# One Trainium2 kernel, 8 cores: the delta rule's key tiles, its triangular inverse and the loads of the later weight panels, reordered

## The edit

All four key tiles are derived at once into "kbg" ("kb" goes), transposed features have two buffers, and the latent and output-gate products come in four parts between the steps of the key tiles. Gates of the first branch come after the last key tile; those of the second, in two halves, in the first pass of the inverse, as do the query products. GpSimd's mask products ("offd", "upper") go: ScalarE writes only the wanted blocks of each product into two cleared buffers ("ysb16", "ysb32"). GpSimd's work on key and value scales and head norms waits for "xblk_ready". The blocks for the triangular solve and the DRAM layouts pair two heads, so that a row of 2x16 values is contiguous. Rotary keys are turned once for all heads before the norm, and the key gain is applied in the copy to "kT". Panel "w_ukv" changes places with "w_gb1"; panel "w_ya" and all behind it are loaded after the last transition product. Engine by engine in the order of the file, cut to the core (the first lines are masks and panels; then SyncE, TensorE, ScalarE, VectorE, GpSimd):

```diff
     m["causal64"] = j >= r
     m["neg64"] = np.where(j >= r, 0.0, NEG)
-    for b in (16, 32):
-        m[f"level{b}"] = near(2 * b) & ~near(b) & (j > r)
+    m["odd16"] = (p // 16 % 2 == 1) & (j >= 0)
     m["block16"] = np.where(near(BL) & (j > r), -1.0, 0.0)
     m["expand16"] = near(BL)
...
-          ("w_gb1", KD, W8, "gates_mm", 2), ("w_ukv", KVL // P, 2 * W8, "mproj_mm", TT),
+          ("w_ukv", KVL // P, 2 * W8, "mproj_mm", TT), ("w_gb1", KD, W8, "gates_mm", 2),
           ("w_uq", QL // P, H * QK, "mproj_mm", TT + 1), ("w_ya", KD, W8, "y_mm", 1), ("w_yb", KD, W8, "y_mm", 2),
           ("w_o0", KD, W8, "o_mm", 1)]
...
+                if name == "w_ya":
+                    sp.wait_ge(s["trans_mm"], TT)
...
                             sp.dma_start(dst, src).then_inc(s["small_loaded"], 16)
-                if n == PAN["w_uq"]:
+                if n == PAN["w_gb1"]:
 
...
                     for t in range(TT):
-                        sp.dma_start(xrow[:, t, :, :], x_d[:, tile(t), :].rearrange("h r i -> r h i")).then_inc(s["xrow_loaded"], 16)
+                        sp.dma_start(xrow[:, t, :, :].rearrange("p (a b) i -> p a (b i)", b=2),
+                                     x_d[:, tile(t), :, :].rearrange("a r b i -> r a (b i)")).then_inc(s["xrow_loaded"], 16)
                     sp.wait_ge(s["xrow_loaded"], 16 * TT)
...
-                if t == 0:
-                    pe.wait_ge(s["gsum_exp"], 1)
-                    gates(0, 2)
-                if t == 1:
-                    for m in range(KVB, NB):
-                        to_tokens(m)
-            queries_by_feature()
-            pe.wait_ge(s["gT_taken"], 2 * TT + 2)
...
-            last.then_inc(s["gqk_mm"], 1)
+            keys_by_feature(1)
+            decay_rows(1)
+            key_products(0)
+            latents_and_gate(4, 6)
+            decay_rows(2)
+            keys_by_feature(2)
+            key_products(1)
+            latents_and_gate(6, KD)
+            decay_rows(3)
+            keys_by_feature(3)
+            key_products(2)
+            key_products(3)
+            pe.wait_ge(s["gT_taken"], 2 * TT)
+            gates(0, 5, xg[:, :, own], 0, KD)
+
+            def query_products():
+                queries_by_feature()
+                pe.wait_ge(s["gT_taken"], 2 * TT + 2)
...
                 for t in tiles:
-                    pe.wait_ge(s["off16_ready"], t + 1)
-                    chunk_products(4 + t % 2, offd[:, t], inv[:, t]).then_inc(s["y16_mm"], 1)
+                    chunk_products(4 + t % 2, upper[:, t], inv[:, t]).then_inc(s["y16_mm"], 1)
+                if not p:
+                    query_products()
...
+                    chunk_products(b, invT[:, t], ysb16[:, t % 2])
+                    chunk_products(b + 1, ysb16[:, t % 2], invT[:, t]).then_inc(s["u16_mm"], 1)
...
                     chunk_products(4 + t % 2, upper[:, t], inv[:, t]).then_inc(s["y32_mm"], 1)
                 if p:
                     scan_step(3)
+                else:
+                    pe.wait_ge(s["gqk_taken"], 1)
+                    gates(1, 0, xown, 0, KD // 2)
...
-                    chunk_products((6, 2)[t % 2], invT[:, t], ysb[:, t % 2]).then_inc(s["u32_mm"], 1)
+                    chunk_products((6, 2)[t % 2], invT[:, t], ysb32[:, t % 2]).then_inc(s["u32_mm"], 1)
+                if not p:
+                    gates(1, 0, xown, KD // 2, KD)
...
                     last.then_inc(s["z_mm"], 1)
+                if not p:
+                    query_vectors()
...
+            A(junk[OWN_ROWS, 0:QL], cq[OWN_ROWS, :], ACT.Square, accum_out=lss[OWN_ROWS, TT:TT + 1]).then_inc(s["lsq_ready"], 1)
+            take_features(3)
+            decay_exp(3)
+            act.wait_ge(s["lrs_ready"], 1)
+            for i in range(TT):
+                ckv = back[:, i, 2 * H:2 * H + KVL]
+                A(ckv, ckv, ACT.Copy, scale=lrs[:, i:i + 1])
+            A(cq[OWN_ROWS, :], cq[OWN_ROWS, :], ACT.Copy, scale=lrs[OWN_ROWS, TT:]).then_inc(s["latent_ready"], 1)
+            store_blocks(2)
+            store_blocks(3)
 
             act.wait_ge(s["lblk_stored"], 16 * TT)
...
-                    A(ysb[:, t % 2, :, :], heads8(4 + t % 2), ACT.Copy).then_inc(s["y16_taken"], 1)
+                    act.wait_ge(s["ysb_cleared"], 1)
+                    for q in range(4):
+                        r, c0 = slice(q * 32, (q + 1) * 32), q % 2 * 32
+                        last = A(ysb16[r, t % 2, :, c0:c0 + BL], heads8(4 + t % 2)[r, :, c0:c0 + BL], ACT.Copy, scale=M["odd16"][r, 0:1])
+                    last.then_inc(s["y16_taken"], 1)
+                if not p:
+                    for i, o in enumerate((tq, qgT)):
+                        act.wait_ge(s["gT_mm"], 2 * TT + i + 1)
+                        A(o[:, :, :], heads4(i), ACT.Copy).then_inc(s["gT_taken"], 1)
+                    head_squares(2)
+                    head_squares(3)
...
-                    A(ysb[:, t % 2, :, :], heads8(4 + t % 2), ACT.Copy).then_inc(s["y32_taken"], 1)
+                    for c in range(2):
+                        r = slice(c * CH + 32, (c + 1) * CH)
+                        last = A(ysb32[r, t % 2, :, 0:32], heads8(4 + t % 2)[r, :, 0:32], ACT.Copy)
+                    last.then_inc(s["y32_taken"], 1)
...
+                if not p:
+                    sigmoid_gates(1)
+                    act.wait_ge(s["mproj_mm"], TT + 1)
...
-            derive(0)
-            derive(1)
+            for t in range(TT):
+                derive(t)
+            conv(KVB)
+            conv(KVB + 1)
             dve.wait_ge(s["gsum_exp"], 2)
             tt(fl(gtmp[5][:, :, :]), gsum[:, 1, :], gsum[:, 0, :], ALU.subtract).then_inc(s["ekd_in"], 1)
             decays(0)
+            decays(1)
+            conv(KVB + 2)
+            conv(KVB + 3)
             for t in range(TT):
-                if t < LT:
-                    decays(t + 1)
                 uppers(t)
                 if t < LT - 1:
-                    derive(t + 2)
-                if t == 0:
-                    conv(KVB + 2)
-                    conv(KVB + 3)
+                    decays(t + 2)
                 if t == 1:
-                    for m in range(KVB, NB):
-                        copy_tokens(m)
-                    query_norms()
-                if t == LT - 1:
-                    derive_queries()
+                    rotate_keys()
+                if t == 2:
...
             for i in range(1, BL):
-                link(tt(tblk[:, :, 0:i, 0:i], xblk[:, :, 0:i, 0:i].rearrange("p b j c -> p b c j"), bc(lblk[:, :, 0:i, i], i, 2), ALU.mult))
-                last = V.reduce_sum(xblk[:, :, i, 0:i], tblk[:, :, 0:i, 0:i], AX.X)
+                link(tt(tblk[:, :, 0:i, 0:i], xblk[:, 0:i, :, 0:i].rearrange("p j b c -> p b c j"),
+                        bc(lblk[:, 0:i, :, i].rearrange("p j b -> p b j"), i, 2), ALU.mult))
+                last = V.reduce_sum(xblk[:, i, :, 0:i], tblk[:, :, 0:i, 0:i], AX.X)
                 if i < BL - 1:
                     link(last)
             last.then_inc(s["xblk_ready"], 1)
+            for m in range(KVB, NB):
+                copy_tokens(m)
+            query_norms()
+            for par in range(2):
...
                 if not p:
-                    for t in range(TT):
-                        expand(t)
-                if p:
-                    squares(TT)
-                    head_vectors(LT)
-                else:
-                    squares(1)
+                    expand(0)
+                    expand(1)
+                    derive_queries()
+                    expand(2)
+                    expand(3)
...
                     new_state(3)
+                    squares(TT)
                 else:
-                    head_vectors(0)
+                    dve.wait_ge(s["gqk_mm"], 1)
+                    decayed(attnT[:, :, :], OWN_ROWS, 0, LT).then_inc(s["gqk_taken"], 1)
                     squares(2)
+                    squares(3)
...
+            pool.wait_ge(s["gT_taken"], 2 * TT)
+            pool.wait_ge(s["grow_mm"], TT)
+            pool.wait_ge(s["xblk_ready"], 1)
+            G.memset(ysb16[:, :, :, :], 0.0)
+            G.memset(ysb32[:, :, :, :], 0.0).then_inc(s["ysb_cleared"], 1)
+            norm_power(TT)
...
-            pool.wait_ge(s["gnormed"], TT)
-            for t in range(TT):
-                G.tensor_tensor(offd[:, t, :, :], upper[:, t, :, :], bc(M["level16"], H, 1), ALU.mult).then_inc(s["off16_ready"], 1)
-            pool.wait_ge(s["off16_ready"], TT)
-            for t in range(TT):
-                G.tensor_tensor(upper[:, t, :, :], upper[:, t, :, :], bc(M["level32"], H, 1), ALU.mult).then_inc(s["off32_ready"], 1)
...
+            key_scales(0)
+            key_scales(1)
+            head_norm(0)
+            product_scales(0)
+            product_scales(1)
+            head_norm(1)
+            key_scales(2)
+            key_scales(3)
+            x, u = hq[:, :, :], TT
+            pool.wait_ge(s["mproj_taken"], TT + 1)
```

(77 more changed lines are left out.)

271 lines of the change are left out of this document (120 added, 151 removed).

## What the kernel has to compute

```python
def gated_delta_rule(q, k, v, g, beta):
    ...
    gc = jnp.cumsum(g, axis=-1)
    idx = jnp.arange(CHUNK)
    strict = idx[:, None] > idx[None, :]
    causal = idx[:, None] >= idx[None, :]
    decay = jnp.exp(jnp.where(causal, gc[..., :, None] - gc[..., None, :], -jnp.inf))

    kb = k * beta[..., None]
    lower = jnp.where(strict, jnp.einsum("bhncd,bhnsd->bhncs", kb, k) * decay, 0.0)
    eye = jnp.eye(CHUNK, dtype=f32)
    t_inv = lax.linalg.triangular_solve(eye + lower, jnp.broadcast_to(eye, lower.shape),
                                        left_side=True, lower=True)
    u = jnp.einsum("bhncs,bhnsd->bhncd", t_inv, v * beta[..., None])
    w = jnp.einsum("bhncs,bhnsd->bhncd", t_inv, kb * jnp.exp(gc)[..., None])
    attn = jnp.einsum("bhncd,bhnsd->bhncs", q, k) * decay
    qg = q * jnp.exp(gc)[..., None]
    kdec = k * jnp.exp(gc[..., -1:] - gc)[..., None]
    ...
    def step(state, xs):
        u_c, w_c, a_c, qg_c, kd_c, gl_c = xs
        v_new = u_c - jnp.einsum("bhcd,bhde->bhce", w_c, state)
        o = jnp.einsum("bhcd,bhde->bhce", qg_c, state) + jnp.einsum("bhcs,bhse->bhce", a_c, v_new)
        state = state * gl_c[..., None, None] + jnp.einsum("bhcd,bhce->bhde", kd_c, v_new)
        return state, o
    ...

def reference(x, positions, norm1_g, w_in, conv_w, a_log, dt_bias, gdn_norm_g, w_gdn_out,
    ...
    split_points = np.cumsum(IN_SPLITS)[:-1].tolist()
    for l in range(DEPTH):
        h = rms_norm(x, norm1_g[l])
        proj = h @ w_in[l]
        qkv, z, b_raw, a_raw, cq, ckv, k_rot, gates = jnp.split(proj, split_points, axis=-1)

        qkv = jax.nn.silu(causal_depthwise_conv(qkv, conv_w[l]))
        gq, gk, gv = jnp.split(qkv, [GDN_QK_W, 2 * GDN_QK_W], axis=-1)
        gq = l2_norm(gq.reshape(b, s, GDN_HEADS, GDN_DK)) * (GDN_DK ** -0.5)
        gk = l2_norm(gk.reshape(b, s, GDN_HEADS, GDN_DK))
        gv = gv.reshape(b, s, GDN_HEADS, GDN_DV)
        beta = jax.nn.sigmoid(b_raw.astype(jnp.float32))
        log_decay = -jnp.exp(a_log[l].astype(jnp.float32)) * jax.nn.softplus(
            a_raw.astype(jnp.float32) + dt_bias[l].astype(jnp.float32))
        o_a = gated_delta_rule(gq, gk, gv, log_decay, beta).astype(x.dtype)
        o_a = rms_norm(o_a, gdn_norm_g[l]) * jax.nn.silu(z.reshape(b, s, GDN_HEADS, GDN_DV))
        y_a = o_a.reshape(b, s, GDN_V_W) @ w_gdn_out[l]

        mq = (rms_norm(cq, cq_norm_g[l]) @ w_uq[l]).reshape(b, s, MLA_HEADS, MLA_QK)
        kv = (rms_norm(ckv, ckv_norm_g[l]) @ w_ukv[l]).reshape(b, s, MLA_HEADS, MLA_NOPE + MLA_V)
        k_nope, mv = kv[..., :MLA_NOPE], kv[..., MLA_NOPE:]
        k_rot_h = jnp.broadcast_to(k_rot[:, :, None, :], (b, s, MLA_HEADS, MLA_ROPE))
        mk = jnp.concatenate([k_nope, k_rot_h], axis=-1)
        mq = rms_norm(mq, q_norm_g[l])
        mk = rms_norm(mk, k_norm_g[l])
        mq = jnp.concatenate([mq[..., :MLA_NOPE], rope(mq[..., MLA_NOPE:], positions)], axis=-1)
        mk = jnp.concatenate([mk[..., :MLA_NOPE], rope(mk[..., MLA_NOPE:], positions)], axis=-1)
        y_b = chunk_causal_attention(mq, mk, mv) @ w_mla_out[l]

        g_a, g_b = jnp.split(gates, 2, axis=-1)
        merged = jax.nn.sigmoid(g_a) * y_a + jax.nn.sigmoid(g_b) * y_b
        x = x + merged @ w_o[l]

        h2 = rms_norm(x, norm2_g[l])
        x = x + peer_ffn(h2, w_pq[l], sub_keys[l], u_tab[l], v_tab[l])
    return x
```

## Baseline

| what | us |
|---|---|
| median of 3 runs (lowest to highest) | 506.56 (503.22 to 512.89) |
| the profiled execution | 506.89 |
| its span on core 0, the slowest | 505.1 |
| spans of the 8 cores | 492.7 to 505.1 |
| TensorE busy (share of the span) | 326.3 (65%) |
| VectorE busy | 271.0 (54%) |
| GpSimd busy | 218.9 (43%) |
| ScalarE busy | 93.5 (19%) |

### Its profile

One profiled execution on the slowest core, in us unless ns is written; L12 is line 12 of the kernel. 1 busy time (PEld: TensorE's weight loads), 2 busy tenths in 40 slices (PEclk: granted clock), 3 DMA queues, 4 the chain that ended last, 5 costly groups with the idle time before them and its releaser, 6 DMA issues.

```text
span 505.1 us, 6556 instructions; the slowest of 8 cores (492.7 to 505.1 us)
## 1 busy us (share of the span) xinstructions
PE 326.3 (65%) x2579; PEld 169.6 (34%) x2579; DVE 271.0 (54%) x651; ACT 93.5 (19%) x174; POOL 218.9 (43%) x188
## 2 busy tenths in 40 slices
PE   2999999869389387797999810007720583027675
PEld 1445467634244187794545500001100110001110
DVE  0604796936989236658214998688577304650000
ACT  1303114442833112246211202000100000000000
POOL 0000000644194555703000587887578665765620
PEclk9999999998889878999988865556865587559889
DMA  7954030784712285008448499999999999999991
GB/s 152 336 177 183 0 125 2 253 262 163 254 27 94 42 285 219 4 3 311 170 166 334 128 335 294 325 298 318 326 338 328 309 334 332 322 319 332 326 322 56
DMA packets 35023, 112.42 MB, mean 223 GB/s; under 512 B 12848, under 2 KB 12848, under 8 KB 32176
## 3 DMA queue, kind: packets, MB, share of 16 engines
q0 software_dynamic: 18432, 67.12, 40.8%
q1 hardware_dynamic: 12256, 44.36, 25.9%
q10 hardware_dynamic: 4304, 0.52, 0.7%
HBM read 111.20 MB, written 0.79 MB: 222 GB/s over the span
## 4 chain that ended last, share of the span: by engine, by line
PE 39%; DMA 27%; DVE 16%; issue 10%; POOL 5%; ACT 2%; SPq 1%; POOLq 0%; DVEq 0%
DMA ring<-in_v_tab,rows_u 15%; DMA ring<-in_u_tab,rows_u 9%; PE ps L418 6%; PE ps L429 5%; PE ps L859 5%; PE ps L648 4%; DVE ring L1467 3%; PE ps L446 3%; DVE tblk L1265 3%; POOL ring L1582 3%; PE ps L802 2%; PE ps L489 2%; PE ps L767 1%; PE ps L472 1%; DMA wring<-in_w_k 1%
## 5 line engine op out<-in xcount | busy, mean ns | idle before, releaser
L859 PE MATMUL ps<-ring,lw 128*64 128x512 f32 x256 | 81.6, 743 | 116.6 <-DMA ring<-in_v_tab,rows_u 108.6
L1467 DVE SCALAR_TENSOR_TENSOR ring<-ring,h 128x1024 f32<-128x1024 f32 x64 | 77.5, 1224 | 48.5 <-DMA ring<-in_u_tab,rows_u 45.9
L1582 POOL DMA_INDIRECT ring<-in_u_tab,rows_u x64 | 76.1, 1189 | 37.6 <-issue 18.0
L1582 POOL DMA_INDIRECT ring<-in_v_tab,rows_u x64 | 68.9, 1077 | 34.9 <-issue 18.4
L859 PEld LDWEIGHTS ps<-ring,lw 128*64 128x64 f32 x256 | 16.3, 158 | 181.4 <-issue 124.7
L418 PE MATMUL ps<-xg,wring 128*128 128x512 f32 x64 | 29.2, 618 | 9.3 <-DVE xg L1079 9.3
L1504 POOL TENSOR_TENSOR rn<-ms,half_neg 128x8 f32<-128x8 f32 x5 | 8.2, 1657 | 54.1 <-DVE ms L1150 47.1
L429 PE MATMUL ps<-xg,wring 128*128 128x512 f32 x64 | 28.1, 595 | 0.0
L1499 DVE TENSOR_TENSOR yo<-x,ps 128x512 f32<-128x512 f32 x1 | 0.7, 686 | 49.4 <-PE ps L859 49.4
L418 PEld LDWEIGHTS ps<-xg,wring 128*128 128x128 f32 x64 | 12.7, 200 | 25.0 <-issue 15.7
L1504 POOL TENSOR_TENSOR rs<-var,half_neg 128x4 f32<-128x4 f32 x1 | 1.0, 1048 | 41.1 <-DVE var L1112 41.1
(11 more groups left out here) (336 smaller groups left out, 632.2 us busy)
## 6 DMA issues: line engine op xcount, KB each, us to landing
wring<-in_w_pq SPq DMA_DIRECT2D x3, 2048.0 KB, 8.5
wring<-in_w_ga SPq DMA_DIRECT2D x2, 2048.0 KB, 9.8
wring<-in_w_gb SPq DMA_DIRECT2D x2, 2048.0 KB, 13.2
wring<-in_w_y SPq DMA_DIRECT2D x4, 1024.0 KB, 11.4
xT<-in_x SPq DMA_DIRECT2D x8, 256.0 KB, 7.2
wring<-in_w_k SPq DMA_DIRECT2D x8, 256.0 KB, 8.5
wring<-in_w_v SPq DMA_DIRECT2D x1, 2048.0 KB, 16.3
wring<-in_w_q SPq DMA_DIRECT2D x1, 2048.0 KB, 10.4
```

The costliest lines, as they stand in the source:

```text
L859: last = pe.matmul(ps[n * OWN:(n + 1) * OWN, 2, :], lw[:, v // PK % 2, v % PK, :], ring[:, g % RING, n * 512:(n + 1) * 512], start=v == 0, ...
L1467: stt(r, r, 1.0, h2[:, :], ALU.mult, ALU.mult, accum_out=dots[:, n:n + 1]).then_inc(s["dot_done"], 1)
L1582: G.indirect_dma_start(out=ring[:, g % RING, :], out_offset=None, in_=table, in_offset=bass.IndirectOffsetOnAxis(ap=rows_u[:, n:n + 1], ax ...
```

## On the chip

New time over old: 1.0255, so slower.

The changed kernel took 518.95 us (median of 4 runs, 517.32 to 527.04) where the kernel before took 505.86: a ratio of 1.0255, with a 95% interval of 1.0186 to 1.0325. It is slower by 13 us.

A forecast was written before the change was run, and what follows sets the result against it. The prediction took a serial chain between 95 and 240 us as the place of effect: 9 us left at the recurrence's end, less 1 us of new panel waiting, sum minus 8 us, giving 498.5 us, range 487 to 507.

The forecast's parts named there:

- The solve shrinks from 18.9 to 12.5 us: Triangular solve: with GpSimd silent its 15 steps take an estimated 12.5 us instead of 18.9, a gain of 6.5 us.
- The last block row is stored 13 us earlier: Key tiles: VectorE runs them nearly back to back without the 8.37 us gate product; last store 13 us earlier.
- the solve, behind the first gate's product and the latents' transposes, starts 9 us earlier: Start of triangular solve: gate product and latents' transposes now stand ahead of it, so it starts only 9 us earlier.
- the inverse starts 17 us earlier: Start of the inverse: 17 us earlier, from the earlier solve start, shorter solve and shorter way back through DRAM.
- the way back through DRAM: Between solve and inverse: 5.46 us for the rows, now with half the pieces; a gain of 1.5 us.
- The moved products stretch the first pass by 8 us: First pass of the inverse: second gate product, formerly hidden beside the solve, and query products lengthen it by 8 us.
- the query panel costs 2: Query panel: its load waits for the second gate, which gives back 2 us.
- The second pass gains 2 us from head norms out of its way: Second pass of the inverse: 2 us gained because head norms are out of its way.
- One us of new waiting for the late panels: Behind the recurrence: 6 MB more to load in a stretch that moved 225 GB/s; 1 us of new waiting expected.
- the strongest way to the other side: Before output projection: late panels at 225 GB/s, 9.8 MB taking 43 us where 30 are free; about 509 us. Slower: 0.07.

## Afterwards

### Why the prediction was wrong

The prediction was 498.5 us, 8 us faster; measured were 518.95, 13 us slower.

The main cause is the place of the second gate's products. They were put in two halves of 3.6 us into the first pass of the inverse, on the path, and the load of the query panel waits for them. With this product back ahead of the inverse, and nothing else altered but what hangs on it, the ratio to the kernel before fell from 1.0255 (1.0186 to 1.0325) to 1.0044 (1.0006 to 1.0082): the first pass from 26.9 to 22.1 us, and the second, which no longer waits for the query panel, from 34.8 to 29.0. The same step was seen a second time, with the latent products in one piece on both sides: the passes fell from 27.0 and 33.9 to 22.0 and 29.4 us, and the time from 512.8 and 514.55 us (the two lower of four runs) to a median of 504.33.

Two more causes are smaller. The latents in parts delay a gate panel; with the gate ahead and the latents whole as well, the ratio fell on from 1.0044 to 0.9956, about 4.5 us. The late panels alone, added to the kernel before, cost 6.4 us (506.55 to 512.97). But taken out of the changed kernel alone they gave back next to nothing (1.0255 to 1.0238): the loads then ran beside the second pass, which grew from 34.8 to 40.0 us. So these prices can't simply be added. With all three kinds of panel wait taken out and the gate left in the pass the ratio was 1.0103, and the first pass 26.8 us: panels alone don't explain the loss.

Step by step:

- *The solve shrinks from 18.9 to 12.5 us, because GpSimd is silent.* Right: 12.6 us, with the step on 2 elements at 0.17 us instead of 0.98. The Trainium skill has a rule that fits, in "SBUF — State Buffer", section "SBUF: two separate sides": VectorE and GpSimd share a pair of ports, and of a VectorE operation with two SBUF inputs and a GpSimd operation that reads SBUF, the one that starts first holds the pair for its whole instruction while the other is blocked. The trace agrees with it: the slow products are those that began while GpSimd ran, seven of about 1 us beside its mask products and one of 1.30 us beside its squares of the head vectors, and the sums between them, with one input, were as short as after the change (0.16 us on 2 elements).
- *The last block row is stored 13 us earlier, and the solve, behind the first gate's product and the latents' transposes, starts 9 us earlier.* This step failed first. The prediction let the gate's product begin when the last key tile was done, and priced it at its 8.37 us. It didn't ask when the product's second panel would be there. The buffer for it was held by the query latents' panel, whose last part now came at 121 us; the load took 11.0 us from there, TensorE stood still for the last 3.1 of them, and the product took 9.6 us at a granted clock of 0.73 (core 0). The blocks were late as well: the last store was issued 10.1 us earlier, but took 7.9 us to land instead of 2.1. The solve began 2.1 us earlier (median of the cores), not 9.
- *So the inverse starts 17 us earlier.* It started 3.5 us earlier (171.2 to 167.7, median); of all the terms this one was off the most. The prediction took the way back through DRAM as the last wait. That way even shrank by 3 us, instead of the 1.5 forecast (from the store of the solved blocks to the landing of the rows 6.4 us for 9.65). But the last wait was now the key and value projections behind the late gate and their own panel: VectorE waited 7.4 us for the squares of the head vectors, when the rows had long been back (at 164.8, and first spread at 170.5, core 0). With the latents in one piece the gate panel was in time, and the inverse still started only 10.2 us earlier than before, behind the same projections.
- *The moved products stretch the first pass by 8 us, the query panel costs 2.* The mechanism was right. The pass took 6.0 us more than before, and the query panel and its product made the second pass longer by another 6.0: 12 in place of the 10 forecast, so the terms were sized too small. Here the price of the move was seen but set against a gain that didn't come.
- *The second pass gains 2 us from head norms out of its way.* It didn't show: with the query panel in time this pass took 29.0 us, against 28.8 before, and TensorE was busy in 27.6 of the 29.0 on core 0.
- *One us of new waiting for the late panels.* Missed: 6.1 us more up to the output projection (30.1 to 36.2) and 2.5 us more in it (7.4 to 9.9); on core 0 it ran at a granted clock of 0.68, TensorE having stood still for 5.1 us ahead of it. The rate was better than the 225 GB/s that the prediction feared (312 GB/s on core 0), but 35.0 us at that rate are the 10.9 MB that were moved in this stretch, and 30 us would not have held them.

The sum of the steps was 9 us gained at the end of the second pass, less 1 us, so 8 at the first gather. By the medians of the cores it is 3.5 us gained, then 6.0, 6.0, 6.1 and 2.5 lost: 17 us at the first gather in the profiles, and 13 in the times. The forecast named late panels as the strongest way to the other side (its 9 us gained and 13 lost make 510 to 511 us, not the 509 given). They are part of the loss, but not the largest part.

### What to carry to other kernels

When work is moved, follow the buffers and not only the engines: in a ring of panels, splitting or delaying one product delays the load of the panel three places on. Three such loads came onto the path here, and in a fourth place the ones put behind a wait on purpose. The place of a product sets its price: 7.0 us of it, run where TensorE would have waited, held the next stage back by 2.0 us, and in a pass that TensorE fills (23.3 of 26.8 us busy) the two halves of 3.6 us stood on the path at full length. And a load moved out of one stage has to fit into the next: compare its bytes with the time left there at the rate that the trace shows for that stage.

### What the runs showed of the hardware beyond that

A panel loaded beside the inverse isn't free, although no wait names it. In the kernel before, panels moved at 292 GB/s through the first pass; the same pass without them, in the kernel before with only the wait for the late panels added, took 15.8 us on core 0, with TensorE busy for 14.34 us at a granted clock of 0.89. In the kernel before (windows of core 0: span, length, busy us of PE, PEld, DVE, ACT, POOL, granted clock, DMA share, GB/s):

```profile
176.20:197.90 21.70, 17.29 (x422) 16.96 (x424) 10.04 (x22) 3.58 (x6) 11.40 (x8) 0.77 0.81 292
```

TensorE waited there 3.1 us in two gaps that the profile puts down to "issue", against none with the panels late; in the changed kernel such gaps in the second pass came with panels loaded beside it (3.0 us without the wait for the last transition product, 6.9 with all panel waits out) and not without. They stand on each of the 8 cores in these three kernels, 2.2 us or more in all, and in the passes of the other five none is longer than 0.4 us. Beside the next stage of the changed kernel, where TensorE ran 229 instructions in 35.0 us and not 823 in 34.2 as in the second pass, panels at 312 GB/s brought none. The lower clock, a mean between the levels of 1.2 and 2.4 GHz, has a part in the 5.9 us too: TensorE was busy for 2.9 us longer (17.29 for 14.34), and had stood still for 8.9 us ahead of the pass in the kernel before, and for 4.5 us with late panels. What causes the gaps was not tried. One candidate is the fetch of instructions: the profile of the kernel before lists an instruction queue of 20 packets and 0.33 MB, beside the panels' queue on the DMA engines. The Trainium skill says in "Runtime: NRT & Kernel Launch", section "Instruction fetch mechanics", that each sequencer refills its instructions by DMA in blocks of 16 KiB and that the cost of this is mostly hidden. The packets of the trace have that size (0.33 MB by 20), but no run here shows what ended the gaps.
